# Low part of one weight chunk on GpSimd, and all evacuations of the weighted token sums on ScalarE

## The chip, the cores and the metric

The kernel runs as one program on the 8 cores of one Trainium2 chip. The work is split by rows of the sequence: each core computes 128 of the 1024 output rows, with no exchange between cores. The metric is the device time in microseconds of the slowest core. On each core five engines work side by side: TensorE (PE, with its weight loads as PEld), VectorE (DVE), ScalarE (ACT), GpSimd (POOL) and SyncE (SP, which here issues every DMA).

## The reference

One layer of a hybrid block on x of 1 x 1024 x 1024 in float32. What matters here, cut short:

```python
h = rmsnorm(x, norm_mix_pre)
proj = h @ w_in
(g_q, g_k, g_v, g_lr, g_r, d_q, d_k, d_v, i_q, i_k, i_w) = split(proj)
...
# gated heads: every earlier token j adds k_j * decay(j) outer v_j to a state, read by the own rows
gla_out = gla_mixer(g_q, g_k, g_v, g_log, g_r)
# indexer: score = sum_h i_w * relu(i_q . i_k); the 256 best keys of each row are kept
d_q, d_k = rope(d_q), rope(d_k); i_q = rope(i_q); i_k = rope(layernorm(i_k))
dsa_out = softmax over the kept keys of (d_q . d_k / sqrt(128)) @ d_v
x = x + rmsnorm(concat(gla_out, dsa_out) @ w_out)
x = x + rmsnorm(square(relu(rmsnorm(x) @ w_ff1)) @ w_ff2)
```

## The kernel before

Every product that needs float32 precision is made of three matmuls. An operand is split into a high part (a rounded copy) and a low part (the operand less its high part); the product is high x high + high x low + low x high. So each weight chunk of 128 x 2048 goes through three steps: SP loads it into a raw slot; ScalarE copies it to the high part (`high`, L817, tiles `ring_hi` and `more_hi`); VectorE or GpSimd subtracts (`low`, L1255 on VectorE, L1110 on GpSimd, tiles `ring_lo` and `more_lo`). The table `LOW_ON` (L89 to L93) says which of the two engines makes the low part of a chunk, and from it come the counts on which TensorE and SP wait (`low_done`, L270): TensorE for the use of the chunk, SP (`free`, L297) before it loads the next chunk into the same raw slot.

There is no scheduler: each engine runs its own list, in the order of the code, and the lists meet in semaphores. In order of time, on a core:

1. The projections of the small columns (gates, indexer key), the shared keys (chunk KD) and the indexer queries (chunk IQ), TensorE L406 to L512.
2. The indexer key: VectorE normalises and rotates it (L1305 to L1350, into `ik_d`), while GpSimd rotates the indexer query (`rotate`, L1112 to L1126, called at L1141, into `iq_d`). Each of these instructions reads two operands in SBUF. The last two on GpSimd are L1123 (two instructions), the last two on VectorE L1350 (two). TensorE turns both (L504, L508), ScalarE copies the turned ones out as high parts (L893, L896), VectorE makes their low parts out of PSUM (L1365 `iq_s`, L1370 `ik_lo`). Between L1365 and L1370 VectorE also makes the low part of chunk KG, the weights of the gated keys (L1366).
3. TensorE projects two more blocks of shared keys (`dsa_keys`) and computes the indexer logits (L520, L521); ScalarE and VectorE turn these into `scores`. GpSimd waits here for the gates of the later blocks (`later`, L1148 to L1154).
4. VectorE searches the 256th best score of every row in 32 steps (L1396 to L1404). Beside it TensorE, ScalarE and GpSimd project the gated keys with chunk KG (`gla_keys`), weight them with the decay (`weigh`) and sum the tokens into PSUM banks 4 to 7 (`token_sums`). When all seven blocks are summed (semaphore `a_used` at 7), these sums are copied to `at` in eight pieces of 128 x 256, scaled by `w_pre`: the first four on ScalarE (L955), the last four on VectorE (L1417). TensorE waits for them at L634 and L636.
5. VectorE ends the selection: ties (L1412 to L1415), the four evacuations, the mask (`scores`, L1420), the low part of the turned keys (`key_lo`, L1424), and the mask's last step (L1425), which signals `mask_ready`. ScalarE meanwhile evacuates its four pieces, makes the high parts of three chunks of the output weights (L958), and then the high part of the turned keys (`key_hi`, L962). GpSimd rotates the keys, scales the gated queries and keys (`own_gla`, L1202), clears three tiles (L1205 to L1207) and makes the low parts of WO0 and WO1 (L1208, L1209).
6. `mask_ready` releases the softmax on ScalarE and VectorE (L969, L1431), then come the weighted values, the output projection, the norm and the two feed-forward products, which stream 32 chunks of 1 MB.

The edited instructions stand in these lines:

```python
            dve.tensor_tensor(iq_s[64:P, :], ps[64:P, 0, :], iq_s[64:P, :].bitcast(F32), ALU.subtract).then_inc(q["iq_t_lo"], 1)
            low("KG")
...
            dve.wait_ge(q["a_used"], OWN)
            for t in range(4, KT):
                dve.tensor_scalar(at[:, t, :], ps[:, 4 + t // 2, (t % 2) * 256:(t % 2 + 1) * 256], w_pre[:, t:t + 1], None,
                                  ALU.mult).then_inc(q["at_bottom_done"], 1)
```

Of the kernel before, what the change touches and what calls it, by code (L numbers as in the profile page):

```python
# [23 lines left out]
ALU = mybir.AluOpType  # L24
# [8 lines left out]
OWN = NB - 1  # L33
KT = D // P
# [52 lines left out]
        _last[SLOT[_n]] = _n  # L87

LOW_ON = {n: "G" for n in CHUNKS}  # L89
for _n in ("U0", "XT0", "XT1", "XT2", "XT3", "KD", "IQ", "KG", "WO3"):  # L90
    LOW_ON[_n] = "V"
for _n in CHUNKS[FF_FIRST:]:
    LOW_ON[_n] = "V"  # L93
# [23 lines left out]
def block_program(nc, t_in, out):  # L117
    base = ExitStack()
    with base:
# [3 lines left out]
        def region(name, words, *groups):  # L123

            made = []
            for group in groups:
# [6 lines left out]
        ps = base.enter_context(nc.psum_tensor("ps", [P, 8, HALF], F32))  # L133

        raw = sb("raw", [P, RAW_SLOTS, CHUNK_ELEMS])
        ring_hi, ring_lo, w_gv0, w_gr0, _, w_gv1, w_gr1 = region(
            "ring_hold", 8 * CHUNK_ELEMS,
            [("ring_hi", [P, 4, CHUNK_ELEMS], F32R), ("ring_lo", [P, 4, CHUNK_ELEMS], F32R)],
            [("w_gv0", [P, CHUNK_ELEMS]), ("w_gr0", [P, CHUNK_ELEMS]), ("gap_ring", [P, 2, CHUNK_ELEMS]),
             ("w_gv1", [P, CHUNK_ELEMS]), ("w_gr1", [P, CHUNK_ELEMS])])  # L140

        (xt_hi, prob, prob_hi, s_in, qfull_bd, qdec_bd, gla_k_t, _, prob_lo, more_hi, more_lo) = region(
            "xt_hi_hold", KT * S,
            [("xt_hi", [P, KT, S], F32R)],
            [("prob", [P, 4, S]), ("prob_hi", [P, 3, HALF], F32R), ("s_in", [P, HALF]), ("qfull_bd", [P, 4, P]),
             ("qdec_bd", [P, 4, P]), ("gla_k_t", [P, 4, P])],
            [("gap_prob", [P, 4 * S + 5 * HALF]), ("prob_lo", [P, 3, HALF], F32R)],
            [("more_hi", [P, 2, CHUNK_ELEMS], F32R), ("more_lo", [P, 2, CHUNK_ELEMS], F32R)])
        (xt_lo, raw3, attn_m, v_own, o_gla, r_val, mix_hi, mix_lo, x_own, w_post, _, raw4, raw5) = region(
            "xt_lo_hold", KT * S,  # L150
            [("xt_lo", [P, KT, S], F32R)],
# [58 lines left out]
        w_pre = sb("w_pre", [P, KT])  # L210
# [43 lines left out]
        def raw_of(n):  # L254
            r = RAW_SLOT[n]
            return (raw[:, r] if r < RAW_SLOTS else (raw3, raw4, raw5, raw_x, raw_gate, raw_own, raw_at)[r - RAW_SLOTS][:])[:, 0:width(n)]

        def split_of(n):
            s = SLOT[n]
            hi, lo = (ring_hi[:, s], ring_lo[:, s]) if s < 4 else (more_hi[:, s - 4], more_lo[:, s - 4])  # L260
            return hi[:, 0:width(n)], lo[:, 0:width(n)]
# [535 lines left out]
        def _(act):  # L797
# [21 lines left out]
            def scaled(dst, src, scale):  # L819
                return act.activation(dst, src, ACT.Copy, scale=scale)  # L820
# [131 lines left out]
            act.wait_ge(q["qt_ready"], 1)  # L952
            act.copy(q_hi[:], ps[:, 2, :].rearrange("p (h s) -> p h s", h=4)).then_inc(q["q_hi_done"], 1)
            act.wait_ge(q["a_used"], OWN)
            for t in range(4):  # L955
                scaled(at[:, t, :], ps[:, 4 + t // 2, (t % 2) * 256:(t % 2 + 1) * 256],
                       w_pre[:, t:t + 1]).then_inc(q["at_top_done"], 1)
            for n in ("WO0", "WO1", "WO2"):  # L958
                high(n)
            for hh in range(2):  # L960
# [137 lines left out]
        def _(pool):  # L1098
# [13 lines left out]
            def rotate(x, swapped, cos, sin, n, half, doubled=None):  # L1112
# [6 lines left out]
                if doubled is not None:  # L1119
# [22 lines left out]
                   iq_r[:].rearrange("p (n t d) -> p n t d", n=IDX_HEADS, t=2),  # L1142
                   cos_i[:, OWN:, :], sin_i[:, OWN:, :], IDX_HEADS, IDX_DIM // 2,
                   iq_d[:].rearrange("p n (c t d) -> p n c t d", c=2, t=2)).then_inc(q["iq_roped"], 1)

            pool.wait_ge(q["iq_t_ready"], 1)
            pool.wait_ge(q["g_ready"], 1)
# [95 lines left out]
        def _(dve):  # L1243
            seq = [0]

            def link(ins):

                seq[0] += 1
                ins.then_inc(q["v_chain"], 1)
                dve.wait_ge(q["v_chain"], seq[0])  # L1250

            def low(n):
                dve.wait_ge(q["w_hi"], INDEX[n] + 1)
                hi, lo = split_of(n)
                dve.tensor_tensor(lo, raw_of(n), hi.bitcast(F32), ALU.subtract).then_inc(q["low_v"], 1)  # L1255
# [107 lines left out]

            dve.wait_ge(q["iq_t_hi"], 1)
            dve.tensor_tensor(iq_s[64:P, :], ps[64:P, 0, :], iq_s[64:P, :].bitcast(F32), ALU.subtract).then_inc(q["iq_t_lo"], 1)  # L1365
            low("KG")  # L1366
            for hh in range(2):
                cols = slice(hh * HALF, (hh + 1) * HALF)
                dve.wait_ge(q["ik_t_hi"], hh + 1)
# [43 lines left out]
            link(dve.tensor_scalar(need[:, 0:1], count[:], float(S - TOPK), MASK, ALU.subtract, ALU.mult))  # L1413
            link(dve.tensor_tensor(need[:, 1:2], run[:, S - 1:S], need[:, 0:1], ALU.subtract))
            link(dve.scalar_tensor_tensor(out=ties[:], in0=run[:], scalar=need[:, 1:2], in1=ties[:], op0=ALU.is_lt, op1=ALU.mult))  # L1415
            dve.wait_ge(q["a_used"], OWN)
            for t in range(4, KT):  # L1417
                dve.tensor_scalar(at[:, t, :], ps[:, 4 + t // 2, (t % 2) * 256:(t % 2 + 1) * 256], w_pre[:, t:t + 1], None,
                                  ALU.mult).then_inc(q["at_bottom_done"], 1)
            link(dve.scalar_tensor_tensor(out=scores[:], in0=scores[:], scalar=-MASK, in1=ties[:], op0=ALU.mult, op1=ALU.add))  # L1420
            for hh in range(2):
                cols = slice(hh * HALF, (hh + 1) * HALF)
# [194 lines left out]
```

## Time and profile before

| what | value |
|---|---|
| times of three runs | 290.04, 289.80, 287.81 us; median 289.8 us |
| the profiled execution's own time | 289.77 us |
| its span on the slowest core (core 3) | 287.9 us, so 1.9 us lie around it |
| spans of the 8 cores | 284.3 to 287.9 us |
| busy share of the span, core 3 | PE 90%, DVE 79%, ACT 61%, POOL 36% |
| chain that ended last, by engine | PE 33%, DMA 20%, DVE 17%, POOL 12%, ACT 11% |

The span runs from the first to the last instruction of a core. Times in rows are microseconds from the start of the span, the second number is how long the instruction or the merged group took, and a bracket names the idle time ahead of it and what ended it.

### The profile page before, as it was taken

The numbers are of one execution on the slowest core, as the hardware profiler recorded it, in microseconds if no ns is written. First come the engines' busy times: TensorE is split into PE (matmuls) and PEld (weight loads), VectorE is DVE, ScalarE is ACT, GpSimd is POOL, SyncE is SP. The second block draws the span as 40 slices with busy tenths as digits, with TensorE's granted clock in tenths as the row PEclk, the third lists the DMA queues.
The fourth block names the chain that finished last, engine by engine and source line by source line (L and its number), as shares of the span: only waits on it lengthen the run. The fifth ranks groups of instructions, "written<-read, shape, count | busy, mean of one in ns | idle before, by whom it ended". The sixth has DMA issues, their size and how long they took to land.

```text
span 287.9 us, 3770 instructions; the slowest of 8 cores (284.3 to 287.9 us)
## 1 busy us (share of the span) xinstructions
PE 259.0 (90%) x1452; PEld 219.2 (76%) x1452; DVE 226.2 (79%) x299; ACT 176.4 (61%) x220; POOL 103.2 (36%) x79
## 2 busy tenths in 40 slices
PE   0288999999999989999999989899999999999890
PEld 0166798889899979976488868788888888888670
DVE  0488959998999999999897369993999779676732
ACT  1697524767844624115689839468986876778700
POOL 0000024423978999699995910150000000000001
PEclk9999979999999999999999999999999999999997
DMA  6994984030076425679649532998699999999102
GB/s 131 322 305 143 298 316 156 3 134 15 0 209 230 147 99 195 221 245 293 265 151 300 207 146 86 294 335 308 234 292 332 325 338 328 347 330 319 75 0 74
DMA packets 10218, 61.54 MB, mean 214 GB/s; under 512 B 1636, under 2 KB 2008, under 8 KB 3416
## 3 DMA queue, kind: packets, MB, share of 16 engines
q1 hardware_dynamic: 10200, 61.30, 64.5%
q8 instruction: 11, 0.18, 0.2%
q14 instruction: 7, 0.06, 0.1%
HBM read 60.77 MB, written 0.52 MB: 213 GB/s over the span
## 4 chain that ended last, share of the span: by engine, by line
PE 33%; DMA 20%; DVE 17%; POOL 12%; ACT 11%; issue 5%; SPq 0%; DVEq 0%; POOLq 0%; ACTq 0%
PE ps L368 9%; PE ps L370 9%; PE ps L369 9%; POOL ring_lo L1110 7%; DMA raw<-in_IQ 6%; DMA raw<-in_F_7a 5%; DMA raw<-in_F_5a 5%; DVE more_lo L1255 4%; PE ps L390 4%; DVE ring_lo L1255 3%; DMA raw<-in_XT 3%; ACT ring_hi L817 2%; ACT more_hi L817 2%; ACT prob L977 1%; DVE scores L1425 1%
## 5 line engine op out<-in xcount | busy, mean ns | idle before, releaser
L817 ACT CAST ring_hi<-raw 128x2048 fp32r<-128x2048 f32 (+1 forms) x32 | 59.5, 1880 | 14.3 <-DMA raw<-in_U 5.0
L1255 DVE TENSOR_TENSOR ring_lo<-raw,ring_hi 128x2048 fp32r<-128x2048 f32 (+1 forms) x23 | 51.1, 2238 | 17.7 <-ACT ring_hi L817 17.6
L368 PE MATMUL ps<-ring_hi,xt_hi 128*128 128x256 f32 (+1 forms) x152 | 45.1, 297 | 2.6 <-POOL ring_lo L1110 1.4
L370 PE MATMUL ps<-ring_hi,xt_lo 128*128 128x256 f32 (+1 forms) x152 | 44.6, 293 | 0.0
L369 PE MATMUL ps<-ring_lo,xt_hi 128*128 128x256 f32 (+1 forms) x152 | 44.5, 293 | 0.0
L1110 POOL TENSOR_TENSOR ring_lo<-raw,ring_hi 128x2048 fp32r<-128x2048 f32 x9 | 42.8, 4764 | 0.5 <-ACT ring_hi L817 0.5
L1231 POOL TENSOR_SCALAR stat<-stat 128x1 f32<-128x1 f32 x3 | 2.9, 961 | 109.6 <-ACT sq_junk L1093 87.4
L1396 DVE TENSOR_SCALAR_CACHE_REDUCE junk<-scores,key 128x1024 bf16<-128x1024 f32 x32 | 40.9, 1279 | 1.1
L368 PEld LDWEIGHTS ps<-ring_hi,xt_hi 128*128 128x128 f32 x152 | 29.8, 196 | 3.8 <-POOL ring_lo L1110 1.6
L1255 DVE TENSOR_TENSOR more_lo<-raw,more_hi 128x2048 fp32r<-128x2048 f32 x12 | 27.2, 2289 | 6.9 <-ACT more_hi L817 6.8
L369 PEld LDWEIGHTS ps<-ring_lo,xt_hi 128*128 128x128 f32 x152 | 29.8, 196 | 0.5
L370 PEld LDWEIGHTS ps<-ring_hi,xt_lo 128*128 128x128 f32 x152 | 29.8, 196 | 0.3
L817 ACT CAST more_hi<-raw 128x2048 fp32r<-128x2048 f32 x12 | 22.6, 1908 | 4.8 <-DMA raw<-in_F_5b 3.2
L421 PE MATMUL ps<-xt_hi,ring_hi 128*116 128x512 f32 x16 | 7.5, 471 | 14.4 <-ACT xt_hi L820 14.4
L368 PE MATMUL ps<-ring_hi,ht_hi 128*128 128x512 f32 x40 | 15.8, 394 | 1.0 <-DVE ht_lo L1503 1.0
L368 PE MATMUL ps<-ak_hi,ring_hi 128*128 128x256 f32 x56 | 16.0, 286 | 0.4 <-POOL ak_lo L1164 0.4
L1131 POOL TENSOR_TENSOR rstd<-mean_sq,half_neg 128x8 f32<-128x8 f32 x1 | 1.7, 1655 | 40.4 <-DVE mean_sq L1299 40.4
L368 PE MATMUL ps<-ring_hi,x1t_hi 128*128 128x512 f32 x40 | 16.0, 401 | 0.0
L369 PE MATMUL ps<-ak_lo,ring_hi 128*128 128x256 f32 x56 | 15.8, 283 | 0.0
L370 PE MATMUL ps<-ak_hi,ring_lo 128*128 128x256 f32 x56 | 15.8, 283 | 0.0
L421 PEld LDWEIGHTS ps<-xt_hi,ring_hi 128*116 128x116 f32 x16 | 3.3, 208 | 16.2 <-issue 12.6
L370 PE MATMUL ps<-ring_hi,x1t_lo 128*128 128x512 f32 x40 | 15.6, 391 | 0.0
(272 smaller groups left out, 664.4 us busy)
## 6 DMA issues: line engine op xcount, KB each, us to landing
raw<-in_WO SPq DMA_DIRECT2D x4, 1024.0 KB, 6.4
raw<-in_XT SPq DMA_DIRECT2D x3, 1024.0 KB, 8.5
raw<-in_XN SPq DMA_DIRECT2D x3, 1024.0 KB, 6.0
raw<-in_DQ SPq DMA_DIRECT2D x2, 1024.0 KB, 7.6
w_gr<-in_GR SPq DMA_DIRECT2D x2, 1024.0 KB, 8.2
w_gv<-in_GV SPq DMA_DIRECT2D x2, 1024.0 KB, 8.2
raw<-in_F_0a SPq DMA_DIRECT2D x2, 1024.0 KB, 9.5
raw<-in_F_0b SPq DMA_DIRECT2D x2, 1024.0 KB, 7.2
```

The lines of the kernel that those rows point to most:

```text
L368: pe.matmul(out_ap, a_hi, b_hi, start=first, stop=False, skip_group_check=shared)
L369: pe.matmul(out_ap, a_hi, b_lo, start=False, stop=False, skip_group_check=shared)
L370: return pe.matmul(out_ap, a_lo, b_hi, start=False, stop=last, skip_group_check=shared)
L390: m = pe.matmul(ps[:, bank, :], own_t[:, k, :], w[:, i, :], start=(k == 0), stop=(k == KT - 1))
L421: pe.matmul(ps[0:U0_N, hh, :], u_hi[:, k, :], xt_hi[:, k, cols], start=(k == 0), stop=False)
L817: act.copy(split_of(n)[0], raw_of(n)).then_inc(q["w_hi"], 1)
L977: act.activation(prob[:, h, :], prob[:, h, :], ACT.Exp, bias=p_bias[:, h:h + 1], scale=DSA_DIM ** -0.5, accum_out=p_sum[:, h:h + 1]).then_ ...
L1110: pool.tensor_tensor(lo, raw_of(n), hi.bitcast(F32), ALU.subtract).then_inc(q["low_g"], 1)
L1231: link(pool.tensor_scalar(stat[:, a:a + 1], stat[:, a:a + 1], b, EPS, ALU.add, ALU.add))
L1255: dve.tensor_tensor(lo, raw_of(n), hi.bitcast(F32), ALU.subtract).then_inc(q["low_v"], 1)
L1396: link(dve.tensor_scalar(junk[:], scores[:], thr, None, ALU.is_ge, ALU.add, accum_out=count[:]))
L1425: dve.tensor_tensor(scores[:], scores[:], cap[:], ALU.min).then_inc(q["mask_ready"], 1)
```

## The change

The low part of chunk KG moves from VectorE's list to GpSimd's. It leaves its place between `iq_s` and `ik_lo` on VectorE, and on GpSimd it stands right behind the rotation of the indexer query, ahead of the wait for the gates. The four evacuations that VectorE made move to ScalarE, right behind the four that it had. Nothing else is edited; the waits of TensorE and SP on chunk KG follow the table.

```diff
-for _n in ("U0", "XT0", "XT1", "XT2", "XT3", "KD", "IQ", "KG", "WO3"):
+for _n in ("U0", "XT0", "XT1", "XT2", "XT3", "KD", "IQ", "WO3"):
     LOW_ON[_n] = "V"
@@ scalar
             act.wait_ge(q["a_used"], OWN)
-            for t in range(4):
+            for t in range(KT):
                 scaled(at[:, t, :], ps[:, 4 + t // 2, (t % 2) * 256:(t % 2 + 1) * 256],
-                       w_pre[:, t:t + 1]).then_inc(q["at_top_done"], 1)
+                       w_pre[:, t:t + 1]).then_inc(q["at_top_done" if t < 4 else "at_bottom_done"], 1)
             for n in ("WO0", "WO1", "WO2"):
@@ gpsimd
                    iq_d[:].rearrange("p n (c t d) -> p n c t d", c=2, t=2)).then_inc(q["iq_roped"], 1)
 
+            low("KG")
+
             pool.wait_ge(q["iq_t_ready"], 1)
@@ vector
-            low("KG")
             for hh in range(2):
                 cols = slice(hh * HALF, (hh + 1) * HALF)
                 dve.wait_ge(q["ik_t_hi"], hh + 1)
@@ vector
             link(dve.scalar_tensor_tensor(out=ties[:], in0=run[:], scalar=need[:, 1:2], in1=ties[:], op0=ALU.is_lt, op1=ALU.mult))
-            dve.wait_ge(q["a_used"], OWN)
-            for t in range(4, KT):
-                dve.tensor_scalar(at[:, t, :], ps[:, 4 + t // 2, (t % 2) * 256:(t % 2 + 1) * 256], w_pre[:, t:t + 1], None,
-                                  ALU.mult).then_inc(q["at_bottom_done"], 1)
             link(dve.scalar_tensor_tensor(out=scores[:], in0=scores[:], scalar=-MASK, in1=ties[:], op0=ALU.mult, op1=ALU.add))
```

On GpSimd, behind the rotation of the indexer query (`iq_d`), the list reads so in the piece of the difference that holds the move; `later` are the sums of gates, and the lines of the changed kernel are two higher from here on.

```order
 L1118 TENSOR_TENSOR iq_n<-iq_n,rope_tab 128x256
 L1123 TENSOR_TENSOR iq_d<-iq_n,iq_r 128x8x32 x2
-L1148 TENSOR_TENSOR later<-gate 128x256
-L1149 TENSOR_TENSOR later<-later,gate 128x256
-L1152 TENSOR_TENSOR later<-later,gate 128x256
-L1153 TENSOR_TENSOR later<-later,gate 128x256
+L1110 TENSOR_TENSOR ring_lo<-raw,ring_hi 128x2048
+L1150 TENSOR_TENSOR later<-gate 128x256
+L1151 TENSOR_TENSOR later<-later,gate 128x256
 L1154 TENSOR_TENSOR later<-later,gate 128x256
```

The instruction on `ring_lo` is new on this list; the sums `later` keep their order behind it.

On VectorE, from the last steps of the indexer key's rotation (`ik_d`) to the first score, the list of the kernel before reads:

```order
L1345 TENSOR_TENSOR ik_c<-ik_c,rope_tab 128x512 [waits v_chain]
L1350 TENSOR_TENSOR ik_d<-ik_c,ik_sq 128x16x32 [waits v_chain]
L1350 TENSOR_TENSOR ik_d<-ik_c,ik_sq 128x16x32
L1330 SCALAR_TENSOR_TENSOR gate<-ps,rstd,gate_b_sb 128x256 [waits gates_ready] x4
L1365 TENSOR_TENSOR iq_s<-ps,iq_s 64x512 [waits iq_t_hi]
L1255 TENSOR_TENSOR ring_lo<-raw,ring_hi 128x2048 [waits w_hi]
L1370 TENSOR_TENSOR ik_lo<-ps,ik_hi 128x512 [waits ik_t_hi] x2
L1360 SCALAR_TENSOR_TENSOR gate<-gate,decay 128x1024 [waits gate_log]
```

The same place on VectorE in the changed kernel reads:

```order
L1347 TENSOR_TENSOR ik_c<-ik_c,rope_tab 128x512 [waits v_chain]
L1352 TENSOR_TENSOR ik_d<-ik_c,ik_sq 128x16x32 [waits v_chain]
L1352 TENSOR_TENSOR ik_d<-ik_c,ik_sq 128x16x32
L1332 SCALAR_TENSOR_TENSOR gate<-ps,rstd,gate_b_sb 128x256 [waits gates_ready] x4
L1367 TENSOR_TENSOR iq_s<-ps,iq_s 64x512 [waits iq_t_hi]
L1371 TENSOR_TENSOR ik_lo<-ps,ik_hi 128x512 [waits ik_t_hi] x2
L1362 SCALAR_TENSOR_TENSOR gate<-gate,decay 128x1024 [waits gate_log]
```

The instruction on `ring_lo` is gone; the rest stands as before.

On VectorE at the end of the selection, from the ties to the mask's last step, the list of the kernel before reads:

```order
L1414 TENSOR_TENSOR need<-run,need 128x1 [waits v_chain]
L1415 SCALAR_TENSOR_TENSOR ties<-run,need,ties 128x1024 [waits v_chain]
L1418 TENSOR_SCALAR at<-ps,w_pre 128x256 [waits a_used,v_chain]
L1418 TENSOR_SCALAR at<-ps,w_pre 128x256 x3
L1420 SCALAR_TENSOR_TENSOR scores<-scores,ties 128x1024
L1424 TENSOR_TENSOR key_lo<-ps,key_hi 128x512 [waits key_hi_done,v_chain]
L1424 TENSOR_TENSOR key_lo<-ps,key_hi 128x512 [waits key_hi_done]
L1425 TENSOR_TENSOR scores<-scores,cap_sb 128x1024
```

The same place on VectorE in the changed kernel reads:

```order
L1415 TENSOR_TENSOR need<-run,need 128x1 [waits v_chain]
L1416 SCALAR_TENSOR_TENSOR ties<-run,need,ties 128x1024 [waits v_chain]
L1417 SCALAR_TENSOR_TENSOR scores<-scores,ties 128x1024 [waits v_chain]
L1421 TENSOR_TENSOR key_lo<-ps,key_hi 128x512 [waits key_hi_done,v_chain]
L1421 TENSOR_TENSOR key_lo<-ps,key_hi 128x512 [waits key_hi_done]
L1422 TENSOR_TENSOR scores<-scores,cap_sb 128x1024
```

The four evacuations are gone, and the two steps on `ties` and `scores` now follow each other directly; on ScalarE the row `at` x4 ahead of the three copies to `ring_hi` becomes `at` x8.

## Rows read from the trace of the kernel before

**Rows 1.** Chain that ended last, core 3, 56 to 61 us: start, us, what.

```profile
56.75 0.69 DVE iq_s L1365
57.47 2.29 DVE ring_lo L1255
59.80 1.30 DVE ik_lo L1370 x2
```

**Rows 2.** Timeline of PE, core 3: start, us, line, tile [idle before <-releaser].

```profile
57.50 0.39 PE L368 MATMUL ps<-ring_hi,xt_hi 128*128 128x256 f32 x1 [0.58 <-DVE iq_s L1365]
...
61.14 0.50 PE L520 MATMUL ps<-ik_hi,iq_s 128*128 128x512 f32 x1 [0.51 <-DVE ik_lo L1370]
```

**Rows 3.** Timeline of POOL, core 3, 51 to 89 us.

```profile
51.17 0.80 POOL L1118 TENSOR_TENSOR iq_n<-iq_n,rope_tab 128x256 f32<-128x256 f32 x1
52.05 1.95 POOL L1123 TENSOR_TENSOR iq_d<-iq_n,iq_r 128x256 f32<-128x256 f32 x2
62.36 0.74 POOL L1148 TENSOR_TENSOR later<-gate 128x256 f32<-128x256 f32 x1 [8.37 <-DVE gate L1360]
...
88.03 4.63 POOL L1110 TENSOR_TENSOR ring_lo<-raw,ring_hi 128x2048 fp32r<-128x2048 f32 x1
```

**Rows 4.** Timeline of DVE, core 3, 50 to 55 us; L1350 as a pair and its first alone.

```profile
50.80 0.57 DVE L1343 TENSOR_TENSOR ik_sq<-ik_c,rope_tab 128x256 f32<-128x256 f32 x1
51.30 0.96 DVE L1344 TENSOR_TENSOR ik_sq<-ik_c,rope_tab 128x256 f32<-128x256 f32 x1
...
53.43 1.71 DVE L1350 TENSOR_TENSOR ik_d<-ik_c,ik_sq 128x512 f32<-128x512 f32 x2
...
53.43 1.11 DVE L1350 TENSOR_TENSOR ik_d<-ik_c,ik_sq 128x512 f32<-128x512 f32 x1
```

**Rows 5.** Timeline of POOL and of DVE on core 2, the same instructions.

```profile
51.87 2.21 POOL L1123 TENSOR_TENSOR iq_d<-iq_n,iq_r 128x256 f32<-128x256 f32 x2
...
52.37 2.25 DVE L1350 TENSOR_TENSOR ik_d<-ik_c,ik_sq 128x512 f32<-128x512 f32 x2
```

**Rows 6.** Timeline of DVE, core 3, 135 to 147 us.

```profile
135.79 1.72 DVE L1415 SCALAR_TENSOR_TENSOR ties<-run,need,ties 128x1024 f32<-128x1024 f32 x1
137.54 1.66 DVE L1418 TENSOR_SCALAR at<-ps,w_pre 128x256 f32<-128x256 f32 x4
139.12 1.44 DVE L1420 SCALAR_TENSOR_TENSOR scores<-scores,ties 128x1024 f32<-128x1024 f32 x1
141.43 1.29 DVE L1424 TENSOR_TENSOR key_lo<-ps,key_hi 128x512 fp32r<-128x512 f32 x2 [0.88 <-ACT key_hi L962]
142.64 3.81 DVE L1425 TENSOR_TENSOR scores<-scores,cap_sb 128x1024 f32<-128x1024 f32 x1
```

**Rows 7.** Timeline of POOL, core 3, 135 to 151 us.

```profile
135.70 2.40 POOL L1202 TENSOR_TENSOR own_gla<-own_gla,q_n 128x256 f32<-128x256 f32 x2
138.06 1.42 POOL L1202 TENSOR_TENSOR own_gla<-own_gla,k_n 128x256 f32<-128x256 f32 x2
...
140.83 10.11 POOL L1110 TENSOR_TENSOR ring_lo<-raw,ring_hi 128x2048 fp32r<-128x2048 f32 x2
```

**Rows 8.** Timeline of ACT, core 3, 133 to 147 us.

```profile
133.44 1.57 ACT L820 ACTIVATE at<-ps,w_pre 128x256 f32<-128x256 f32 x4 [2.28 <-PE ps L370]
134.89 5.51 ACT L817 CAST ring_hi<-raw 128x2048 fp32r<-128x2048 f32 x3
140.75 1.08 ACT L962 CAST key_hi<-ps 128x512 fp32r<-128x512 f32 x2 [0.35 <-PE ps L608]
...
146.54 0.63 ACT L970 ACTIVATE r_log<-r_val 128x512 f32<-128x512 f32 x1 [0.66 <-DVE scores L1425]
```

**Rows 9.** Busy time by stretch, core 3: PE, PEld, DVE, ACT, POOL (instructions), PEclk, DMA.

```profile
200.00:215.00 15.00, 15.00 (x70) 12.40 (x69) 14.10 (x8) 13.96 (x12) 0.00 (x0) 1.00 0.80 255
```

**Rows 10.** The same view of core 5, 47 to 53 us.

```profile
47.00:50.00 3.00, 0.88 (x7) 0.67 (x7) 2.96 (x7) 2.63 (x3) 2.81 (x3) 1.00 0.03 14
50.00:53.00 3.00, 3.00 (x17) 3.00 (x16) 2.90 (x5) 2.70 (x3) 2.84 (x4) 0.51 0.03 8
```

## Prediction
> **What bounds the kernel now.** I read four views, in this order. The page's busy shares name no single bound: TensorE is at 90% of the span, VectorE at 79%, ScalarE at 61%, GpSimd at 36%, so GpSimd seems to have room. The chain that ended last shows where VectorE counts. Around 57 us it runs through VectorE alone: low part of the turned indexer query (`iq_s`), low part of chunk KG, low part of the turned indexer key (`ik_lo`) [rows 1]. TensorE waits at both ends of that piece: 0.58 us for `iq_s` ahead of the next projection, 0.51 us for `ik_lo` ahead of the first indexer logits [rows 2]. Third, the timeline of GpSimd: from the end of `iq_d` (52.05 + 1.95 = 54.00) it has nothing until 62.36, with 8.37 us of idle time [rows 3]. That is the gap into which KG is put. Fourth, the end of the selection: ScalarE waits for L1425 on VectorE, the mask's last step, and goes on without a break from there [rows 8]. L1425 takes 3.81 us [rows 6], which asks for a reason. Later, in the feed-forward stage, TensorE is busy 15.00 of 15 us [rows 9], so what is lost or won before it is not made up there: the loads of that stage are issued as raw slots come free, and they shift with it.
>
> **How VectorE and GpSimd get in each other's way.** Rows 3 and 4 show it at a small scale. L1118 on GpSimd is issued at 51.17, while L1343 runs on VectorE (50.80 to 51.37). L1344, the next on VectorE, is issued at 51.30 and takes 0.96 us where L1343, of the same size, took 0.57: it ends at 52.26, 0.29 us after L1118 ended (51.97). So L1118, which had asked first, went ahead of L1344, and VectorE stood still for all of it. The large case is L1425: issued at 142.64, inside the first of GpSimd's two low parts, which began at 140.83 [rows 6, 7]. Such a low part takes 4.63 us when undisturbed [rows 3], so it ended at about 145.46, and L1425 at 146.45, 0.99 us later. GpSimd's pair took 10.11 us against 2 x 4.63 = 9.26: its second waited for L1425 in turn. All of these read two operands in SBUF. `key_lo`, with one operand in PSUM, ran its two pieces in 1.29 us under the same GpSimd instruction [rows 6] and was not held up. My reading: instructions of the two engines that read so take turns, whole instruction by whole instruction, in the order in which they ask.
>
> The Trainium skill states this as a rule against such a move (SBUF — State Buffer, section "Who interferes with whom"): GpSimd and VectorE's second port share one exclusive lock, the first to issue holds it for its whole instruction, and the other blocks fully rather than going slower. The 3.81 us of L1425 agree with that. If the port were shared at half pace instead, the 0.6 us instruction below would take about 1.2 us and the first term would come out near 0.1 us in place of 4.0.
>
> **First part, KG on GpSimd.** The new instruction is issued at 54.00, right behind `iq_d`; its operands are ready. On VectorE the first L1350 has been waiting since 53.43 and runs until 54.54; the second is issued then and ended at 55.14, so it needs 0.60 us [rows 4]. By the turns above the low part of KG goes between them: 54.54 + 4.63 = 59.17, and the second L1350 ends at 59.77 instead of 55.14, 4.63 us later. Behind it on VectorE are queued the four gate instructions and `iq_s`, and for them wait TensorE (turns of `ik_d`, then the projection at 57.50, then the logits), and through it ScalarE. The projection starts at 57.50 + 4.63 = 62.13. What is gained: VectorE no longer makes KG's low part (2.29 us) ahead of `ik_lo`. `ik_lo` is then ready at 61.38 + 0.69 + 1.30 = 63.4 and TensorE comes to it later than that, so of the 2.29 us only TensorE's wait of 0.51 comes back. Sum: 4.63 - 0.51 = 4.1; back-to-back matmuls overlap a little, and I take +4.0 us at the logits. Scores, search, GpSimd's chain on the gated keys and all behind it start from there.
>
> Bounds: from below -0.5, if GpSimd's turn comes only after both L1350. This is what core 2 would give: there `iq_d` ends at 54.08 and the pair of L1350 at 54.62 [rows 5], so the second L1350 is already in its turn when KG asks. Two of the 8 cores (1 and 2) stand so; the metric is the slowest core, and the slowest now, core 3, stands the other way, so I stay near it. From above +4.2, if KG goes ahead of both. GpSimd's own delay costs nothing: KG ends at 59.17, and the sums `later` wait for gates that come after. TensorE needs KG only behind the logits. The load that waits for KG's raw slot was released at 57.47 + 2.29 = 59.76 and now at 59.17.
>
> **Second part, the evacuations on ScalarE.** Times here are in the frame of before. VectorE loses four instructions (137.54 to 139.12, 1.58 us), but waits for `key_hi` behind them (0.88 us idle before `key_lo` [rows 6]), so this saving becomes idle time. ScalarE gains four: 1.57 us [rows 8]. Its copies to `ring_hi` then end at 134.89 + 5.51 + 1.57 = 141.97, `key_hi` starts there instead of at 140.75 (+1.22), and `key_lo` ends at about 143.9. This lies under GpSimd's low part, behind which L1425 waits anyway; without that cover it costs 1.22 us. GpSimd is where it is lost. Two equal pairs on `own_gla` took 2.40 and 1.42 us [rows 7]: the first gave a turn of 0.98 us to L1415. Now L1420 follows L1415 directly, at 137.54 instead of 139.12, and falls among the same instructions, so GpSimd gives a second turn of about 0.98 us. Its low part of WO0 then starts at 141.81 instead of 140.83 and ends at 146.44, and L1425 ends 0.99 us later, at 147.4 instead of 146.45: +1.0 us on `mask_ready`. Bounds: 0, if L1420 costs GpSimd nothing, to +1.2, the ScalarE delay in full.
>
> **The clock.** In the changed kernel TensorE has little but the turns of `ik_d` to do until 62.13. On core 5 a stretch of 3 us with PE busy 0.88 was followed by one with a granted clock of 0.51, near the lower of its two levels (1.2 of 2.4 GHz) [rows 10]. The pieces that follow here, projection and logits, lie on the path. A stretch like that of core 5 takes back about half of its 3 us, 1.5; bounds 0 to 1.5, and I take 1.0, nearer to the row, as part of a fall may lie in the wait.
>
> **Sum.** The profiled execution took 289.77 us (span 287.9 and 1.9 around it), practically the median of 289.8. 289.8 + 4.0 + 1.0 + 1.0 = 295.8 us, 2.1% slower.
>
> **Rivals.**
> *KG hides in GpSimd's gap.* VectorE is not held up, because the turn falls behind L1350 on the slowest core as on core 2, or because a held instruction only goes slower. For it: core 2, and the 8.37 us of idle GpSimd. Against it: L1344 and L1425. It gives -0.5 + 1.0: 290.3 us, not slower than a measurement can tell. It decides as soon as the second L1350 asks before KG does.
> *Both savings count in full.* VectorE's 2.29 and 1.58 us both leave the path: 285.9 us. Against it: TensorE idles only 0.51 us ahead of the logits, and VectorE idles 0.88 us ahead of `key_lo`.
> *Only the first part costs.* L1420 finds a free place and the clock stays up: 289.8 + 4.0 = 293.8 us. This lies in the forecast's own range.
> *The clock falls twice*, in the long wait and once more behind it on the slowest core: 289.8 + 4.0 + 1.0 + 3.0 = 297.8 us. Against it: TensorE is dense again from the logits on.
>
> **How the numbers follow.** Forecast with its variants (293.6 to 297.5): 0.78. KG hides: 0.13. Both savings: 0.04. Two falls or worse: 0.05. A difference of about 1%, 2.9 us, is what a measurement of this kernel can tell from no change; so faster holds the 0.04, within 1% the 0.13 and a hundredth of the forecast's low edge, slower the rest, 0.82. The range leaves out the case of both savings and some of the tail above 298: 290.0 to 298.0 us. The likeliest case's own range is 293.6 to 297.5.
>
> **What would show it.** Right: the second L1350 (L1352 after the change) takes about 5.2 us on most cores while GpSimd makes KG; the first logits on core 3 start near 65.2 instead of 61.14; GpSimd's two `own_gla` pairs both take near 2.4 us; L1425 (now L1422) still ends about a microsecond after WO0's low part; `mask_ready` some 5 us later than before, and a stretch with PEclk under 1 near 62 us. Wrong: L1350 as short as before with KG running beside it; or the logits late and the end not, which would mean that the feed-forward stage gives the time back.

## The result, and the profile after

| | kernel before | changed kernel |
|---|---|---|
| times | 290.04, 289.80, 287.94, 287.81 us | 295.03, 295.29, 295.42, 302.62 us |
| median | 288.87 us | 295.36 us |
| ratio, comparable runs | | 1.022 (95% interval 1.018 to 1.027) |
| profiled execution: time, span of the slowest core | 289.77 us, 287.9 us (core 3) | 295.03 us, 293.2 us (core 0) |
| spans of the 8 cores | 284.3 to 287.9 us | 285.2 to 293.2 us |

The change costs 2.2%, 6.5 us; the forecast was 295.8 us. TensorE's granted clock was lower on cores 0 and 1 in the run of 302.62 us, which the ratio leaves out, and on half of the cores or more on the chips of the experiments, where the kernel before takes 297 to 302 us, so each experiment is read against the kernel before on its own chip.

The page's first part is the same as before to a tenth for VectorE (226.2 us of busy time then), although 2.29 us of KG and 1.58 us of evacuations have left it:

```profile
PE 259.7 (89%) x1452; PEld 220.1 (75%) x1452; DVE 226.1 (77%) x294; ACT 177.9 (61%) x224; POOL 108.7 (37%) x80
```

The chain that ended last on core 0, at the place of [rows 1] (start, us, what), shows where they went. KG has left the chain, and the pair on `ik_d` has taken its place:

```profile
53.30 5.52 DVE ik_d L1352 x2
58.81 1.57 DVE gate L1332 x4
60.42 0.70 DVE iq_s L1367
61.16 0.58 PE ps L368
```

An engine that is held in the middle of its list counts as busy, so the busy share says nothing of it; the duration of a known instruction does. (On cores 2 and 4, which are not held, as shown below, VectorE's busy time is 222.9 us.) The pair took 1.71 us in [rows 4]. GpSimd on core 0, the same stretch as [rows 3]:

```profile
51.03 1.68 POOL L1123 TENSOR_TENSOR iq_d<-iq_n,iq_r 128x256 f32<-128x256 f32 x2
52.68 4.99 POOL L1110 TENSOR_TENSOR ring_lo<-raw,ring_hi 128x2048 fp32r<-128x2048 f32 x1
63.70 0.73 POOL L1150 TENSOR_TENSOR later<-gate 128x256 f32<-128x256 f32 x1 [6.04 <-DVE gate L1362]
```

The view of one line, L1352 on core 0, separates the two instructions (shortest, middle and longest duration in ns, then the start of the first and of the last in us):

```profile
L1352 DVE TENSOR_TENSOR ik_d<-ik_c,ik_sq x2: 677/2796/4916, 53.3 to 58.1; 128x512 f32<-128x512 f32 x2
```

The first takes 4.92 us and the second 0.68. VectorE's list around it:

```profile
52.15 1.11 DVE L1347 TENSOR_TENSOR ik_c<-ik_c,rope_tab 128x512 f32<-128x512 f32 x1
53.30 5.52 DVE L1352 TENSOR_TENSOR ik_d<-ik_c,ik_sq 128x512 f32<-128x512 f32 x2
58.74 1.65 DVE L1332 SCALAR_TENSOR_TENSOR gate<-ps,rstd,gate_b_sb 128x256 f32<-128x256 f32 x4
60.42 0.69 DVE L1367 TENSOR_TENSOR iq_s<-ps,iq_s 64x512 fp32r<-64x512 f32 x1
61.14 1.29 DVE L1371 TENSOR_TENSOR ik_lo<-ps,ik_hi 128x512 fp32r<-128x512 f32 x2
```

KG was issued at 52.68, while L1347 ran on VectorE (to 53.26), and got its turn behind that one, ahead of both instructions on `ik_d`; KG ended at 57.67, and the pair at 58.82. Six of the eight cores show a pair of 5.52 or 5.53 us. The other two, cores 2 and 4, do not; core 2, in the same execution, VectorE and then GpSimd:

```profile
51.27 2.26 DVE L1352 TENSOR_TENSOR ik_d<-ik_c,ik_sq 128x512 f32<-128x512 f32 x2
...
52.94 5.04 POOL L1110 TENSOR_TENSOR ring_lo<-raw,ring_hi 128x2048 fp32r<-128x2048 f32 x1
```

There KG was issued at 52.94, when the second of the pair already stood in its turn (it ended at 53.53), as on core 2 in [rows 5]. The spans divide in the same way:

```profile
core 0: 293.2 us, clock 0.981
...
core 2: 285.2 us, clock 0.990
core 3: 291.6 us, clock 0.984
core 4: 285.4 us, clock 0.991
core 5: 291.3 us, clock 0.984
```

Held cores need 291.3 to 293.2 us, the other two 285.2 and 285.4. In the other comparable runs of the changed kernel the spans fall into two groups as well (284.9 to 286.7 and 291.5 to 293.7 us), with other cores in each.

The clock, in the busy time by stretch on core 0 (the columns of [rows 9]):

```profile
57.00:60.40 3.40, 1.09 (x8) 0.86 (x8) 3.38 (x6) 0.84 (x2) 0.67 (x1) 1.00 0.32 80
60.40:67.20 6.80, 6.04 (x26) 5.94 (x27) 3.11 (x4) 2.98 (x5) 1.46 (x2) 0.50 0.30 114
```

TensorE has 1.09 us of work in 3.40 us, and then runs at the lower of its two levels (1.2 of 2.4 GHz) for the whole 6.8 us in which the projection and the first logits are made. Before, the same 6.8 us on this core were at full clock. All six held cores have such a stretch, 6.8 us long on five of them and 3.4 us on core 6; the two cores that are not held have none there. TensorE's list shows its two ends, for [rows 2]:

```profile
61.16 0.58 PE L368 MATMUL ps<-ring_hi,xt_hi 128*128 128x256 f32 x1 [1.20 <-DVE iq_s L1367]
...
66.45 0.63 PE L520 MATMUL ps<-ik_hi,iq_s 128*128 128x512 f32 x1
...
67.73 0.40 PE L520 MATMUL ps<-ik_hi,iq_s 128*128 128x512 f32 x1
```

From `iq_s` to the first logits it has no wait left: the projection, 5.29 us long, hides `ik_lo` altogether.

The end of the selection on core 0: VectorE for [rows 6], GpSimd for [rows 7], ScalarE for [rows 8].

```profile
141.37 1.72 DVE L1416 SCALAR_TENSOR_TENSOR ties<-run,need,ties 128x1024 f32<-128x1024 f32 x1
143.12 1.64 DVE L1417 SCALAR_TENSOR_TENSOR scores<-scores,ties 128x1024 f32<-128x1024 f32 x1
148.00 1.29 DVE L1421 TENSOR_TENSOR key_lo<-ps,key_hi 128x512 fp32r<-128x512 f32 x2 [3.24 <-ACT key_hi L962]
149.21 3.83 DVE L1422 TENSOR_TENSOR scores<-scores,cap_sb 128x1024 f32<-128x1024 f32 x1
...
141.28 2.40 POOL L1204 TENSOR_TENSOR own_gla<-own_gla,q_n 128x256 f32<-128x256 f32 x2
143.64 2.39 POOL L1204 TENSOR_TENSOR own_gla<-own_gla,k_n 128x256 f32<-128x256 f32 x2
...
147.40 10.11 POOL L1110 TENSOR_TENSOR ring_lo<-raw,ring_hi 128x2048 fp32r<-128x2048 f32 x2
...
139.00 3.03 ACT L820 ACTIVATE at<-ps,w_pre 128x256 f32<-128x256 f32 x8 [2.28 <-PE ps L370]
...
153.13 0.63 ACT L970 ACTIVATE r_log<-r_val 128x512 f32<-128x512 f32 x1 [1.69 <-DVE scores L1422]
```

Both pairs on `own_gla` now take 2.40 us, where the second took 1.42. From the start of the ties to ScalarE's `r_log` it is 153.13 - 141.37 = 11.76 us, on all eight cores 11.76 or 11.77; before it was 10.75 (135.79 to 146.54, [rows 6, 8]). VectorE's saving turned into idle time: 3.24 us ahead of `key_lo` in place of 0.88.

What lies behind `r_log` lasts as long as before: from its start to the end of the span the median core takes 140.2 us, against 139.9.

### The profile page after: what moved, and what is told of

Read it like the earlier page. It is cut to its first block, busy times and chain, and to the rows that moved or that the text cites. A ratio compares the mean times of both kernels' runs of the same rounds, so it can differ in the third digit from the quotient of the medians.

```text
span 293.2 us, 3769 instructions; the slowest of 8 cores (285.2 to 293.2 us)
## 1 busy us (share of the span) xinstructions
PE 259.7 (89%) x1452; PEld 220.1 (75%) x1452; DVE 226.1 (77%) x294; ACT 177.9 (61%) x224; POOL 108.7 (37%) x80
## 4 chain that ended last, share of the span: by engine, by line
PE 45%; DVE 15%; POOL 12%; ACT 11%; DMA 9%; issue 5%; SPq 0%; DVEq 0%; POOLq 0%; ACTq 0%
PE ps L368 14%; PE ps L370 14%; PE ps L369 13%; POOL ring_lo L1110 7%; DMA raw<-in_IQ 6%; ACT ring_hi L817 4%; DMA raw<-in_XT 3%; DVE ring_lo L1257 2%; DVE more_lo L1257 2%; DVE ik_d L1352 2%; ACT prob L977 1%; DVE scores L1422 1%; PE ps L390 1%; DVE gate L1332 1%; PE ps L757 1%
## 5 line engine op out<-in xcount | busy, mean ns | idle before, releaser
L1257 DVE TENSOR_TENSOR ring_lo<-raw,ring_hi 128x2048 fp32r<-128x2048 f32 (+1 forms) x22 | 48.8, 2236 | 15.6 <-ACT ring_hi L817 15.5
L1110 POOL TENSOR_TENSOR ring_lo<-raw,ring_hi 128x2048 fp32r<-128x2048 f32 x10 | 47.8, 4789 | 0.5 <-ACT ring_hi L817 0.5
```

The source lines that it names most:

```text
L1110: pool.tensor_tensor(lo, raw_of(n), hi.bitcast(F32), ALU.subtract).then_inc(q["low_g"], 1)
```

## The experiments

Two theories stand against each other. *Turns*: instructions of VectorE and GpSimd that read two operands in SBUF go one after the other, whole, in the order in which they ask, so KG holds up `ik_d`, and TensorE's wait behind it costs clock as well. *Load*: something else of the change costs the time, the evacuations on ScalarE or GpSimd's work as such, and the pair on `ik_d` is only where it shows. The first four kernels ran on one chip, the next four on a second, the last four on a third. Beside the time, which the slowest core of all eight sets, the text gives a time for one half of the chip, cores 0 to 3 on the first chip and cores 4 to 7 on the other two: the span of the slowest of these four, as the median over the runs.

**e1, the first part alone.** KG on GpSimd, evacuations as before (the first part of the change's diff).

> Only the first part of the change: KG's low part on GpSimd right behind the rotation of the indexer query; the four evacuations stay on VectorE. Theory (turns): the pair on ik_d takes about 5.5 us on the cores where KG's low part asks ahead of its second, as in the changed kernel; the second pair on own_gla is back at 1.42 us and the mask's last step about 1.0 us earlier against the end of the search. Time about 1.0 us below the changed kernel: 294.4. Rival (the second part costs nothing, all of the loss is the first part's): 295.4, and own_gla 2.40 again.

Measured: 306.45 us against 301.74, +4.7; on cores 0 to 3, 299.2 against 294.5, +4.7 as well. Three cores of the profiled execution are held, with pairs of 6.04, 5.52 and 6.05 us, and have spans of 301.6 to 305.1 us; the other five have 298.4 to 299.4. The second pair on `own_gla` is back at 1.41 and 1.42 us on cores 2 and 3 alone; on the other six it takes 2.40 us or a little more here too, so this part of the expectation held on two cores only (in e10, the same kernel on the third chip, it is 1.41 to 1.43 us on all eight). The first part alone carries most of the slowdown.

**e2, the second part alone.** Evacuations on ScalarE, KG as before (the second part of the diff).

> Only the second part: all eight evacuations on ScalarE, KG's low part stays on VectorE. Theory: the second pair on own_gla takes 2.40 us instead of 1.42, WO0's low part on GpSimd starts 1.0 us later against the search, the mask's last step ends 1.0 us later: 289.9 us against 288.9 before. Rival 1 (no cost): 288.9. Rival 2 (VectorE's four evacuations leave the path): 287.3.

Measured: 301.11 us against 301.74, no cost that this chip could show; on cores 0 to 3, 294.4 against 294.5. On these cores the rows move as in the changed kernel: both `own_gla` pairs 2.40 us, and 11.63 or 11.64 us from the ties to the end of the mask's last step, where before has 10.66. The run left the time of this part open.

**e3, the changed kernel with KG behind `ik_d`.** One wait is added, so that GpSimd asks only after VectorE has issued its last instruction that reads twice in SBUF:

```diff
+            pool.wait_ge(q["ik_roped"], 1)
             low("KG")
```

> The changed kernel, but GpSimd waits for the rotated indexer key (the last instruction on ik_d) before KG's low part. Theory (turns): no instruction of VectorE with two SBUF operands is held but the gate step behind ik_lo, which has time; ik_d takes 1.3 to 2.3 us on all cores, the first logits come about 0.6 us earlier than before against ik_d, and with the +1.0 of the second part the time is 289.3 us. Rival (the move costs because GpSimd's work makes VectorE slower wherever it stands, or because TensorE is late for another reason): near 294 to 295.

Measured: 301.08 us against 301.74, 5.4 us below e1 on the same chip (e1 lacks the second part as well, which e2 shows to cost no time there); on cores 0 to 3, 294.15 against 294.5. KG is made on GpSimd, 1.23 us later than its list would allow, and no core's pair is over 1.99 us. Core 0, GpSimd and VectorE:

```profile
53.72 4.60 POOL L1110 TENSOR_TENSOR ring_lo<-raw,ring_hi 128x2048 fp32r<-128x2048 f32 x1 [1.23 <-DVE ik_d L1353]
...
51.92 1.72 DVE L1353 TENSOR_TENSOR ik_d<-ik_c,ik_sq 128x512 f32<-128x512 f32 x2
53.56 1.65 DVE L1333 SCALAR_TENSOR_TENSOR gate<-ps,rstd,gate_b_sb 128x256 f32<-128x256 f32 x4
55.24 0.69 DVE L1368 TENSOR_TENSOR iq_s<-ps,iq_s 64x512 fp32r<-64x512 f32 x1
55.97 1.29 DVE L1372 TENSOR_TENSOR ik_lo<-ps,ik_hi 128x512 fp32r<-128x512 f32 x2
57.17 2.23 DVE L1363 SCALAR_TENSOR_TENSOR gate<-gate,decay 128x1024 f32<-128x1024 f32 x1
```

This one view holds both halves of the rule. The gates, `iq_s` and `ik_lo` have an operand in PSUM; beside KG they take 1.65, 0.69 and 1.29 us, as on core 0 after, where KG is over when they run. L1363 reads twice in SBUF: issued at 57.17, under KG, it ends at 59.40, 1.08 us after KG (58.32), and takes 2.23 us instead of 1.21. Only the sums `later` wait for it. So GpSimd's work as such costs nothing here; what stands beside it does.

**e4, the changed kernel with KG's low part in four pieces** of 512 columns, with no wait added:

```diff
-            low("KG")
+            for i in range(4):
+                c = slice(i * 512, (i + 1) * 512)
+                m = pool.tensor_tensor(kg_lo[:, c], raw_of("KG")[:, c], kg_hi[:, c].bitcast(F32), ALU.subtract)
+            m.then_inc(q["low_g"], 1)
```

> The changed kernel with KG's low part on GpSimd made in four pieces of 512 columns at the same place. Theory (turns, whole instruction by whole instruction): the second instruction on ik_d waits for one piece, about 1.2 us, not for all 4.6, so the pair takes near 2.2 us and the time falls to 289.9 to 291.0 us. Rival (GpSimd holds the port across its list, or the two share at half pace): the pair stays near 5.5 us and the time at 295, or the pair near 2.5 with GpSimd's pieces slowed by as much.

Measured: 301.27 us against 301.74; on cores 0 to 3, 294.2 against 294.5. The longest pair is 2.81 us, and the four pieces stretch to 5.91 us in turn. Core 0, VectorE's pair and then its two instructions singly, GpSimd's first piece and then all four:

```profile
51.53 2.81 DVE L1357 TENSOR_TENSOR ik_d<-ik_c,ik_sq 128x512 f32<-128x512 f32 x2
...
51.53 1.11 DVE L1357 TENSOR_TENSOR ik_d<-ik_c,ik_sq 128x512 f32<-128x512 f32 x1
...
52.57 1.78 DVE L1357 TENSOR_TENSOR ik_d<-ik_c,ik_sq 128x512 f32<-128x512 f32 x1
...
52.05 1.74 POOL L1150 TENSOR_TENSOR ring_lo<-raw,ring_hi 128x512 fp32r<-128x512 f32 x1
...
52.05 5.91 POOL L1150 TENSOR_TENSOR ring_lo<-raw,ring_hi 128x512 fp32r<-128x512 f32 x4
```

The same columns of work in the same place, in shorter instructions, no longer hold VectorE for long. That is what turns by whole instructions ask for; by the theory of load the delay would have stayed. The pair came out at 2.81 us and not at the 2.2 that were expected, since its first instruction waited for the end of `iq_d` as well (1.11 us for 0.60). With 2.81 us, and pieces that are slower by about as much, the run comes near what the expectation gives for sharing at half pace; the single rows tell the two apart. The second instruction was issued at 52.57, behind the first piece (issued at 52.05, ended at 53.79), and ended at 54.35, 0.56 us after that piece; at half pace its 0.60 us would have become 1.2, not 1.78.

**e5, the changed kernel with TensorE kept busy.** 19 matmuls whose result nobody reads are added in TensorE's waits, 14 behind the turns of `iq_d` and 5 behind those of `ik_d`:

```diff
+            pe.wait_ge(q["kd_evac"], 4)
+            for _ in range(14):
+                pe.matmul(ps[:, 6, :], xt_hi[:, 0, own], xt_hi[:, 1, 0:HALF], start=True, stop=True)
...
+            for _ in range(5):
+                pe.matmul(ps[:, 6, :], xt_hi[:, 0, own], xt_hi[:, 1, 0:HALF], start=True, stop=True)
```

> The changed kernel with 19 more matmuls of 512 columns into a PSUM bank that nothing reads: 14 while TensorE waits for ik_d, 5 while it waits for iq_s (the output is the reference's). It keeps TensorE at work through the wait. Theory (the wait on held cores lets the granted clock fall to its lower level, which costs 1.4 to 2.6 us there): no stretch with a granted clock of 0.5 between 55 and 70 us on the held cores, the first logits 3.7 us after iq_s begins instead of 5.4 to 6.0, and the time 1.5 to 2.0 us below the changed kernel, that is about +4.5 us against before. Rival (the fall has another cause, or what it costs is hidden behind other waits): the same time as the changed kernel, +6.5 us, or more by what the added matmuls take.

Measured: 300.38 us against 296.61, +3.8; on cores 4 to 7, 291.9 against 288.5, +3.4. In the profiled execution the +3.8 comes from another cause than the hold. Cores 0 to 3, which set the time, are not held (pairs of 1.70 to 2.26 us), but the added matmuls delay TensorE itself there: on core 0, with a pair of 2.26 us, the first logits come 10.98 us after its start, where core 2 after has 7.58. Cores 4 to 7 are all held (5.58 or 5.59 us), and there the matmuls only fill the wait: on core 4 the last of them ends at 59.95, as `iq_s` does (59.93). No core has the lower level between 55 and 70 us. Busy time by stretch on core 4:

```profile
52.00:58.00 6.00, 5.67 (x36) 4.75 (x35) 5.96 (x5) 0.59 (x1) 4.49 (x1) 1.00 0.05 5
58.00:64.00 6.00, 5.96 (x42) 5.21 (x41) 4.33 (x8) 4.14 (x7) 1.39 (x2) 1.00 0.41 169
```

From the start of the pair to the first logits it is 10.91 us (52.05 to 62.96), where the changed kernel has 13.15 on core 0 and 12.49 on core 3. So the fall of the clock cost 2.2 and 1.6 us there, and the hold remains without it. The changed kernel was not run on this chip, so its time there is not known, and the time of e5 carries the added matmuls: the price of the clock rests on the rows of the held cores.

**e6, the second part alone again**, beside e5, e7 and e8.

> Only the second part again, as all runs of the first call had disturbed cores. Theory: own_gla 2.40 and 2.40, from the start of the step on ties to the end of the mask's last step 11.6 us instead of 10.7, time +1.0 us against before. Rival 1: +0.0 (what is late there is caught up behind). Rival 2: -1.5.

Measured: 297.21 us against 296.61, +0.6; on cores 4 to 7, 288.95 against 288.5. Rows as in e2, here on all eight cores (core 4: 11.67 us from the ties to the end of the mask's last step).

**e7, KG behind `ik_d`, evacuations as before** (e3 without the second part).

> Only the first part, with GpSimd waiting for the rotated indexer key ahead of KG's low part; the evacuations stay as before. Theory: the first logits come 0.5 to 0.7 us earlier against the start of ik_d than before and nothing else changes: -0.6 us against before (288.3 where before is at 288.9). Rival (the logits' gain is taken back by the score steps, which wait for ScalarE): 0.0.

Measured: 296.30 us against 296.61, -0.3; on cores 4 to 7, -0.7. On core 6 the first logits come 6.61 us after the start of an undisturbed pair (51.81 to 58.42), against 7.28 on core 0 before: VectorE's 2.29 us give back 0.67, since the projection hides the rest. With pairs of 1.71 or 1.72 us it is the same: 7.03 us on core 0 in e3, 7.71 on core 3 before.

**e8, e7 with the mask's last step ahead of `key_lo`**, so that it is through before GpSimd begins WO0's low part:

```diff
+            dve.tensor_tensor(scores[:], scores[:], cap[:], ALU.min).then_inc(q["mask_ready"], 1)
             for hh in range(2):
...
-            dve.tensor_tensor(scores[:], scores[:], cap[:], ALU.min).then_inc(q["mask_ready"], 1)
```

> As the run before it, and the mask's last step moved ahead of key_lo on VectorE, so that it asks before GpSimd's low part of WO0 does. Theory (turns): that step takes 1.2 us instead of 3.8 and GpSimd waits 1 us for it; the softmax then starts when TensorE has the first attention logits, 0.6 to 1.0 us earlier: -1.2 to -1.6 us against before. Rival (GpSimd asks first, or the chain behind the mask hangs on something else): the step still takes 3.8 us, -0.6; or it takes 1.2 and the time stays at -0.6.

Measured: 296.36 us against 296.61, the same as e7, where 0.6 to 1.0 us less than e7 was expected. Core 7, VectorE:

```profile
138.00 1.23 DVE L1423 TENSOR_TENSOR scores<-scores,cap_sb 128x1024 f32<-128x1024 f32 x1
139.14 1.28 DVE L1427 TENSOR_TENSOR key_lo<-ps,key_hi 128x512 fp32r<-128x512 f32 x2
143.55 1.22 DVE L1433 CUSTOM_DVE_ANT_0 prob<-ps,scores 128x1024 f32<-128x1024 f32 x1 [3.13 <-PE ps L370]
```

The step takes 1.23 us in place of 3.8 and ends some 4 us before anyone uses it: the softmax now waits 3.13 us for TensorE's products with the keys. From the ties to the first `prob` it is 10.35 us here, 10.70 before on this core. Of 2.6 us, 0.35 came through on cores 6 and 7, and nothing on the other six, which have 10.99 to 11.70 us where the same cores in e7 have 10.70 to 11.49.

**e9 to e12, the changed kernel, its two parts and e8's kernel side by side** on a third chip, five rounds each.

> The changed kernel beside its parts on one chip, with nothing edited. If the parts add up, its distance to the kernel before is that of KG on GpSimd alone (4.0 by the prediction's first term, with 1.6 to 2.6 of clock behind it: 5.6 to 6.6) plus that of the evacuations alone (1.0 by the rows, 0.4 to 0.6 as the time has shown it): +6.0 to +7.5 us. If they share a wait, it is less than the sum of the two runs by a microsecond or more.

> KG on GpSimd, evacuations as before. By the turns and the clock fall behind them: 5 to 6.5 us slower than before, ik_d pair 5.5 us on the held cores. If the slowdown of the changed kernel came mostly from the evacuations, it is under 2 us.

> Evacuations on ScalarE, KG on VectorE as before. By the rows of the late part +1.0 us; if the delay of the mask is taken up further on, 0 to 0.5.

> KG on GpSimd behind a wait for ik_d, the mask's last step ahead of key_lo, evacuations on VectorE. By the turns theory the hold is gone: 0.3 to 1.2 us faster than before, and 6 to 8 us faster than the changed kernel. If a busy GpSimd itself slowed VectorE or TensorE, it is slower than before by 1 us or more.

| kernel | us | against 297.72 (before) | lowest to highest | cores 4 to 7, against 289.8 (before) |
|---|---|---|---|---|
| e9, changed | 302.49 | +4.8 | 298.32 to 302.98 | 293.5, +3.7 |
| e10, KG on GpSimd alone | 302.63 | +4.9 | 300.76 to 303.83 | 293.1, +3.3 |
| e11, evacuations alone | 298.42 | +0.7 | 296.74 to 303.37 | 289.5, -0.3 |
| e12, KG behind `ik_d`, mask first | 297.34 | -0.4 | 296.65 to 297.65 | 288.35, -1.45 |

The first part is the slowdown, here too; the second adds at most what e11 shows, and nothing that e9 less e10 shows. The changed kernel was expected at +6.0 to +7.5 and came out at +4.8, 1.7 us less than on the chip of the result: that expectation missed. With it e12, expected 6 to 8 us below the changed kernel, came out 5.15 below, and e10, at +4.9, just under its 5 to 6.5. The profiled execution of e10 points to why a held core counts for less here. On cores 4 to 7, held and free cores stand side by side as in the result:

```profile
core 4: 285.2 us, clock 0.982
core 5: 291.0 us, clock 0.983
core 6: 291.1 us, clock 0.976
core 7: 284.4 us, clock 0.992
```

Cores 5 and 6 are held (pairs of 5.53 us), 4 and 7 are not (2.26 and 2.25): 5.8 to 6.7 us apart in one execution, without the second part. On cores 0 to 3, where the time is set, cores that are not held reach 294 to 296 us as well (the profile of e9), since the stretch behind `r_log` takes 147.8 to 149.7 us there, at a lower granted clock. The single run of e9 at 298.32 us, whose profile there is, agrees: none of its cores 0 to 3 is held, and it is 4.0 us below the next. Whether held cores lose less clock later was not settled.

One more placing shows in e9 (and on two cores each in e1 and e10, with pairs of 6.04 or 6.05 us), and it is the one of the prediction. On core 5 KG was issued at 53.95, behind the issue of the first instruction on `ik_d` and ahead of the second. The two are shown here singly, then GpSimd:

```profile
53.43 1.12 DVE L1352 TENSOR_TENSOR ik_d<-ik_c,ik_sq 128x512 f32<-128x512 f32 x1
...
54.47 5.01 DVE L1352 TENSOR_TENSOR ik_d<-ik_c,ik_sq 128x512 f32<-128x512 f32 x1
...
53.95 4.97 POOL L1110 TENSOR_TENSOR ring_lo<-raw,ring_hi 128x2048 fp32r<-128x2048 f32 x1
```

## Why the prediction came out as it did

The time was 0.4 us from the forecast, but not each term was: two misses and a difference between cores cancelled, so that the number came so close is partly luck. The 295.8 us stood on 289.8 us; against the median of 288.87 the change is +6.5 us where +6.0 was forecast. The table sets core 0 after against core 3 before, the slowest of each, which start the pair on `ik_d` at almost the same time (53.30 and 53.43):

| stretch | before, core 3 | after, core 0 | difference | predicted |
|---|---|---|---|---|
| start of the pair to the first logits | 7.71 | 13.15 | +5.44 | +4.0 and most of +1.0 |
| first logits to the ties | 74.65 | 74.92 | +0.27 | 0 and the rest of +1.0 |
| ties to `r_log` | 10.75 | 11.76 | +1.01 | +1.0 |
| `r_log` to the end of the span | 141.36 | 140.07 | -1.29 | 0 |

Less the 0.13 us by which core 0 starts the pair earlier, this is 293.2 - 287.9 = 5.3 us of span.

**KG holds VectorE: right in kind, +4.0 was too much.** With the clock kept up (e5) the stretch from the pair to the logits is 10.91 us, 3.2 above core 3 before and 3.6 above core 0 before, where the pair ran undisturbed in 1.29 us. The hold of 4.30 us on e5's core 4 (5.59 - 1.29) less the gain of 0.67 makes these 3.6. A turn of KG measured 4.2 us on the pair in the changed kernel (5.52 - 1.29) and 4.41 in the other placing (5.01 - 0.60), where 4.63 was taken from GpSimd's undisturbed instruction. And 0.43 us of core 3's own pair (1.71 - 1.29) was a wait for `iq_d`; where KG goes ahead of both, the pair no longer has it. The prediction placed KG between the two instructions; in the profiled execution it stands ahead of both on all held cores, which was the upper bound (+4.2), and between them in e9. Which placing a core gets goes by how its two lists stand in that execution. So the sign given for core 3, first logits near 65.2, came out at 64.71 by other terms: its pair starts 1.21 us earlier than before, and its projection runs at the lower level of the clock. The turns themselves are shown, by e3 and e4. The Trainium skill (SBUF — State Buffer, section "Who interferes with whom") also says which instructions are exempt: a VectorE instruction with at most one input in SBUF, outside the 2-port performance modes, does not contend with GpSimd. The trace agrees: 1.65, 0.69 and 1.29 us under KG in e3.

**The gain of 2.29 us shrinks to TensorE's wait: right.** 0.51 was taken, 0.67 measured (e7).

**The second part, +1.0 us on the mask: right in the rows, unclear in the time.** `own_gla` gave the second turn of 0.98 us, WO0's low part starts 6.03 us behind the ties on core 0 (141.37 to 147.40) in place of 5.04, and `r_log` is 1.0 us later against the ties on every core. In the time of e6 and e11, 0.6 and 0.7 us of it can be seen, in e2 and in e9 against e10 none; the runs differ among themselves by as much.

**The clock, +1.0 with 0 to 1.5: too little.** This term failed. It was sized from a stretch of 3 us at the lower level [rows 10]; here the stretch is 6.8 us on five cores, and on core 0 it covers the whole projection. It cost 1.6 us on core 3, 2.2 on core 0 up to the logits, and there 0.27 more in the logits, 2.5 in all.

**Nothing is given back behind the mask: right on the median core** (140.2 against 139.9 us). Core 3 before was the slowest partly through a long stretch there, 141.36; core 0 after has no such, and so 1.3 us fell out of the comparison of the slowest cores. Why cores differ there was not tried.

**The rivals.** KG hiding in the gap is what happens, on two of eight cores: 285.2 and 285.4 us, no slower than before. But the chip waits for the slowest, and all eight cores free was seen in no profile of the kernel with this order. That both savings count is excluded by VectorE's idle time of 3.24 us and by e7. Only the first part costing is close to what the third chip shows (e10 as slow as e9); on the chip of the result it was not run alone. The clock did not fall twice: behind the one fall core 0 has 1.00 in every stretch from 67.2 to 280 us; that one fall cost 2.5 us, more than its bound of 1.5.

## What to carry to other kernels

Ahead of a move to an engine with idle time, write down beside which instructions of the other engine the moved one will run: a long GpSimd instruction that reads SBUF belongs beside VectorE instructions with an operand in PSUM, or in pieces no longer than the wait that VectorE can bear. One wait on GpSimd, which costs nothing there, makes some 5 us of difference (e3 against e1, e12 against e10; each pair differs in one more edit, for which e2, and e8 against e7, showed no cost or gain in the time). Look for held instructions by comparing durations of equal instructions, not by busy shares, and price a wait on TensorE with the clock that it loses afterwards.

## What the runs showed beside this

- An execution has two kinds of cores, held and free, 6 us apart, decided by a microsecond or two in how the two lists stand to each other (KG 0.6 us ahead of the pair on core 0, 1.7 us behind its start on core 2), and by their spans the cores change kind from run to run. In the three comparable runs of the changed kernel four to six of the eight cores have the longer span; with the slowest as the metric, the hold was paid in full in each.
- The lower granted clock lasted 6.8 us after TensorE had been at 1.09 us of work in 3.4 us, longer than the two waits ahead of it (3.47 us for `ik_d`, 1.20 for `iq_s`), and over work that was dense again (6.04 of 6.80 us busy).
- On the chips of the experiments the granted clock also showed values between the two levels over long dense stretches. In e9, core 2, PEclk and DMA share stand ahead of the last number:

```profile
240.00:260.00 20.00, 20.00 (x82) 16.66 (x81) 14.10 (x8) 14.11 (x12) 0.00 (x0) 0.81 1.00 350
```

TensorE is busy for all of the 20 us and is granted 0.81, the same in each microsecond of it; the kernel before had 1.00 in this stretch on the chip of the result.
